# Respacing the Fourier steps of the last sequence in an eight-core encoder layer

## The chip, the cores and the metric
One Trainium2 chip, all 8 cores, one launch. Each core works on two prompt sequences of its own (2048 tokens each) and on a quarter (2048 tokens) of one sample sequence of 8192 tokens. The metric is the device time of the slowest core in microseconds (us). The core profiled here is core 5, the slowest of the profiled execution.

## The reference, cut to what matters
```
h = h + W_out( sig(g_a) * W_ao(WinGQA(rope(q),rope(k),v)) + sig(g_f) * W_f(Re FFT2_group(u)) )
    with [q|k|v|u|g_a|g_f] = RMSNorm(h) @ W_in
h = h + W_down(relu(RMSNorm(h) @ W_up)^2)
final RMSNorm

def fourier_mix(u):
    ug = u.astype(float32).reshape(B, L, 4, 128)
    f = fft2(ug, axes=(1, 3), norm="ortho").real
```
The transform over the length L is what the change touches. For the sample sequence L = 8208 = 108 x 76. It is computed in two stages: first 76 transforms of 108 points (steps "A"), then, after a trip through device memory, transforms of 76 points with twiddles (steps "B"). Every core needs only its own rows of the result, so a third kind of step ("C") picks them out of the assembled frame.

## The kernel before, in words
**Stages.** After a prologue the kernel runs `NS` = 12 stages of 512 tokens. Stages 0 to 3 are the first prompt sequence, 4 to 7 the second, 8 to 11 the sample. A stage is: gates and the two branch projections (L1459, L1470 for attention, L1475 for Fourier, which reads `fT`), the output projection (L1484, L1493), norm and transposes, the up-projection (L1510) with the next stage's attention mixed in (L1154, L1183), and the down-projection (L1523).

**Slots.** The down-projection of a stage is 64 slots (`PTS` = 64): two column halves of 32 slots, each slot four matmuls of 128x512 (L1523). Behind each slot the tensor engine may run steps of the *other* sequences' preparation; the table `fill`, written out by hand with calls of `spread(steps, p0, p1)`, says which. Step k of n goes to position p0 + (p1 - p0)*k // n; position p is slot p % 64 of stage p // 64. So 320 to 383 is stage 5, 384 to 447 stage 6, 448 to 511 stage 7. The same table orders the steps on ScalarE, VectorE, GpSimd and on SP, the queue that issues most DMAs: each engine walks through the slots in order, and SP puts one 512 KB weight chunk (`load_chunk`, L1064) behind every fourth slot. The ring of weight chunks holds seven.

**The sample transform `FS`.** It has 76 A steps, 60 B steps and 20 C steps.
- A (L627): one matmul of 108x110 by 512 columns on a `ucs` buffer. A buffer holds four steps' data and there are five; `sp_uc` (L696) loads them (432 KB each), the first five at position 353, each further one once the last step on its buffer has run. The result is copied by ScalarE on even and VectorE on odd steps (`evacuate`, L825 and L933) and stored four steps at a time to `y_s` (L556).
- B (L645): 12 groups of five steps (`cuts` gives 2, 4, then ten or so of 4 or 5 frequencies). A group reads one `yb` buffer; there are two. The buffers lie on the `ucs` ones and the frame on the `yas` ones, so when the last A step is done SP stores the last rows, waits until all stores have landed, and then loads groups 0 and 1 (`sp_yb`, L707, two DMAs per group). Group j + 2 is loaded when the last step of group j has run. A group of 5 frequencies is 10 rows by 76 partitions, 760 runs of 1 KB.
- C (L657): four 512-column matmuls, evacuated to `souts` and stored by GpSimd (L989) to `fT_scr`. Stage 8 loads them as its `fT` (L1567) at the end of stage 7.

B and C steps take turns on PSUM banks 4 to 7 (`RFF`). Attention of the next stage uses banks 2 to 7 up to the end of the up-projection, and its last normalisation on VectorE (L1225, L1228) frees banks 4 and 5.

**Around the stage boundary** SP waits for the final norm (L1720), stores `yp` (L1575), waits for that store to land, loads the next residual rows (L1539), and only then goes on with weight chunks.

Of the kernel before, what the change touches and what calls it, by code (L numbers as in the profile page):

```python
# [169 lines left out]
def build_program():  # L170
# [56 lines left out]
    A = Arena(nc, SB_BASE, SB_END)  # L227
# [231 lines left out]
    FS = Fourier("fs", 2, NA_S, NB_S, NBO_S, KC_S, fa_s, SPS, TB_s, S_tb[2], [(0, NA_S)], u_s, y_s)  # L459
# [11 lines left out]
    def spread(steps, p0, p1):  # L471

        at = [p0 + (p1 - p0) * k // len(steps) for k in range(len(steps))]
        for k, s in enumerate(steps):
            if s[0] == "K":
                j = steps.index(("P", s[1], 0))
                if at[j] // PTS > at[k] // PTS:
                    at[k:j] = [at[j] // PTS * PTS] * (j - k)
        for p, s in zip(at, steps):
            fill.setdefault((p // PTS, p % PTS), []).append(s)  # L480
# [6 lines left out]
    spread(tile_slots(*segs[2])[:1], 256, 257)  # L487
    spread(tile_slots(*segs[2])[1:], 261, 352)
    spread([("F1", FS, segs[2][1])], 353, 354)
    spread(FS.of("A"), 362, 414)  # L490
    spread(FS.of("B"), 448, 484)
    spread(FS.of("C"), 486, 500)

    def stat(i, c):
        j = (i % 8) * 3 + c
# [1310 lines left out]
```

## Time and profile before
| | us |
|---|---|
| median of 3 runs | 3206.01 |
| lowest and highest of them | 2985.97, 3285.67 |
| the profiled execution, time | 2999.59 |
| the profiled execution, span of core 5 | 2998.1 |
| spans of the other cores in it | 2959.1 to 2989.9 |

The span is read against the profiled execution's own time, which is 1.5 us more. The three runs of the same program lie 10% apart; the rows below are all of the one profiled execution.

### The profile page before, as it was taken

To read this page: it belongs to the slowest core of one execution; us is meant where nothing else is said; L and a number is where in the kernel's file an instruction comes from. 1 tells how busy PE (TensorE), PEld (TensorE's weight loads), DVE (VectorE), ACT (ScalarE), POOL (GpSimd) and SP (SyncE) were. 2 spreads that over 40 slices of the span, in tenths; PEclk is the share of its full clock that TensorE was granted. 3 is DMA by queue.
4 is the path that set the end of the run, shared out by engine and by line. 5 is a ranking of instruction groups with operands and counts; after the bars stand their busy time and mean duration, and the time that the engine had idled before them with its cause. 6 is when DMAs were issued, how large, how long until landed. Compare 5 with 4: busy or idle time off the path is not lost.

```text
span 2998.1 us, 50350 instructions; the slowest of 8 cores (2959.1 to 2998.1 us)
## 1 busy us (share of the span) xinstructions
PE 2710.9 (90%) x16357; PEld 1339.9 (45%) x16357; DVE 1364.7 (46%) x1902; ACT 1079.0 (36%) x2108; POOL 604.0 (20%) x712
## 2 busy tenths in 40 slices
PE   5644588999999999999999999999889999999998
PEld 4421244544554544443554444444334444444453
DVE  3323245456446436346554634634524625345241
ACT  3322134444444334134454433424313424143230
POOL 2532222212222112012331211201111202012100
PEclk9875699999999999999999999999999999999997
DMA  8997698664664574665565567475576464464642
GB/s 185 219 170 154 182 200 214 207 226 148 209 230 141 181 244 144 186 217 166 198 230 177 167 189 251 152 269 190 145 150 210 153 206 154 155 225 141 204 150 96
DMA packets 191145, 557.25 MB, mean 186 GB/s; under 512 B 39109, under 2 KB 61501, under 8 KB 189891
## 3 DMA queue, kind: packets, MB, share of 16 engines
q1 hardware_dynamic: 172063, 481.73, 50.5%
q0 software_dynamic: 15664, 60.58, 10.1%
q10 hardware_dynamic: 3168, 11.72, 1.0%
q8 instruction: 143, 2.34, 0.3%
q14 instruction: 107, 0.88, 0.1%
HBM read 501.41 MB, written 105.11 MB: 202 GB/s over the span
## 4 chain that ended last, share of the span: by engine, by line
PE 74%; DMA 7%; DVE 4%; issue 2%; ACT 1%; SPq 0%; DVEq 0%; ACTq 0%; POOLq 0%
PE ps L1523 20%; PE ps L1510 17%; PE ps L1459 10%; PE ps L588 4%; PE ps L1493 4%; PE ps L1470 3%; PE ps L1475 3%; PE ps L595 2%; PE ps L1183 2%; DMA sb<-wup_bf 2%; DMA sb<-y_s 1%; PE ps L1484 1%; PE ps L1444 1%; PE ps L577 1%; PE ps L1154 1%
## 5 line engine op out<-in xcount | busy, mean ns | idle before, releaser
L1523 PE MATMUL ps<-sb,sb 128*128 128x512 bf16 x3072 | 753.0, 388 | 0.2
L1510 PE MATMUL ps<-sb,sb 128*128 128x512 bf16 x2688 | 609.1, 380 | 10.8 <-DMA sb<-wup_bf 10.8
L1523 PEld LDWEIGHTS ps<-sb,sb 128*128 128x128 bf16 x3072 | 293.4, 99 | 329.4 <-issue 54.7
L1510 PEld LDWEIGHTS ps<-sb,sb 128*128 128x128 bf16 x2688 | 260.9, 98 | 326.5 <-issue 18.8
L1711 DVE TENSOR_TENSOR sb<-sb 128x512 bf16<-128x512 f32 x384 | 266.0, 716 | 282.2 <-ACT sb L1651 279.1
L1651 ACT ACTIVATE sb<-ps 128x512 f32<-128x512 f32 x384 | 225.4, 598 | 402.7 <-PE ps L1510 365.2
L1459 PE MATMUL ps<-sb,sb 128*128 128x512 bf16 x1536 | 351.3, 382 | 17.8 <-PEq L1249 17.8
L1241 POOL TENSOR_TENSOR sb<-sb,sb 128x512 bf16<-128x512 bf16 x184 | 210.7, 1164 | 644.8 <-ACT sb L1192 644.8
L1694 DVE TENSOR_TENSOR sb<-ps,sb 128x512 f32<-128x512 f32 x192 | 131.5, 690 | 335.7 <-PE ps L1470 316.4
L1728 POOL TENSOR_TENSOR mT<-sb,sb 128x512 bf16<-128x512 f32 x96 | 121.3, 1264 | 777.9 <-DVE sb L1694 777.9
L1685 DVE TENSOR_TENSOR sb<-ps,sb 128x512 f32<-128x512 f32 x192 | 130.9, 688 | 306.3 <-PE ps L1523 258.4
L1459 PEld LDWEIGHTS ps<-sb,sb 128*128 128x128 bf16 x1536 | 151.3, 99 | 203.0 <-issue 25.9
L1632 ACT ACTIVATE sb<-ps,sb 128x512 f32<-128x512 f32 x192 | 129.7, 687 | 304.1 <-PE ps L1459 302.5
L588 PE MATMUL ps<-sb,sb 128*128 128x512 bf16 (+1 forms) x784 | 193.7, 392 | 2.0 <-DVE sb L904 1.8
L1225 DVE RECIPROCAL sb<-sb 128x512 f32<-128x512 f32 x48 | 160.9, 3353 | 5.0
L1192 ACT ACTIVATE sb<-ps 128x512 bf16<-128x512 f32 x280 | 151.7, 599 | 7.5 <-PE ps L1154 7.3
L1610 ACT ACTIVATE xn<-sb 128x1024 bf16<-128x1024 f32 x48 | 50.1, 1044 | 276.9 <-DVE sb L1685 276.9
L798 ACT ACTIVATE sb<-ps 128x512 bf16<-128x512 f32 (+1 forms) x98 | 58.5, 597 | 224.7 <-PE ps L588 212.8
L854 DVE SCALAR_TENSOR_TENSOR sb<-sb,sb,sb 128x1024 bf16<-128x1024 f32 (+1 forms) x99 | 133.5, 1349 | 10.3
L1493 PE MATMUL ps<-sb,mT 128*128 128x512 bf16 x576 | 130.2, 379 | 0.0
L588 PEld LDWEIGHTS ps<-sb,sb 128*128 128x128 bf16 (+1 forms) x784 | 76.5, 100 | 100.3 <-issue 19.3
L1470 PE MATMUL ps<-sb,sb 128*128 128x512 bf16 x384 | 101.6, 388 | 14.2 <-DMA sb<-fT_scr 7.7
(133 smaller groups left out, 2767.6 us busy)
## 6 DMA issues: line engine op xcount, KB each, us to landing
sb<-wup_bf SPq DMA_DIRECT2D x192, 512.0 KB, 4.1
sb<-wdn_bf SPq DMA_DIRECT2D x192, 512.0 KB, 3.7
sb<-wg_bf SPq DMA_DIRECT2D x96, 512.0 KB, 5.8
sb<-xsr SPq DMA_DIRECT2D x81, 512.0 KB, 5.5
sb<-xp SPq DMA_DIRECT2D x64, 512.0 KB, 6.6
sb<-waf_bf SPq DMA_DIRECT2D x48, 512.0 KB, 6.8
sb<-wout_bf SPq DMA_DIRECT2D x48, 512.0 KB, 4.9
yp<-sb SPq DMA_DIRECT2D x32, 512.0 KB, 4.2
```

Source lines behind the costliest of these rows:

```text
L588: ins = e.matmul(b.tile[0:nu, :], lhsT=xt[:, kt, 0:nu], rhs=Wu[:, kt, :], start=(kt == 0), stop=(kt == 7))
L854: e.scalar_tensor_tensor(out=xns[i % 3][0:n, :], in0=xst[i % 4][0:n, :], scalar=stat(i, 2)[0:n, :], in1=g1b[0:n, :], op0=ALU.mult, op1=ALU ...
L1192: e.activation(out=pts[(2 * j + h) % 4][:, :], in_=b.tile[:, :], func=AF.Exp, scale=0.125).then_inc(b.free, 1)
L1225: e.reciprocal(out=t1[:, :], in_=t1[:, :]).then_inc(S_rcp.sem, 1)
L1241: e.tensor_tensor(out=p_, in0=p_, in1=mk, op=ALU.mult).then_inc(S_mask.sem, 1)
L1459: ins = e.matmul(b.tile[:, :], lhsT=chunk("g", st, c, kt * 256 + off, 128), rhs=xnT[:, :, kt, :], start=(kt == 0), stop=(kt == 7))
L1470: ins = e.matmul(b.tile[:, :], lhsT=chunk("af", st, c // 2, (c % 2) * 512 + g * 128, 128), rhs=aT[:, g, :], start=(g == 0), stop=(g == 3))
L1493: ins = e.matmul(b.tile[:, :], lhsT=mT[:, c, t * 128:(t + 1) * 128], rhs=chunk("out", st, c // 2, (c % 2) * 1024 + hf * 512, 512), start=( ...
L1510: ins = e.matmul(b.tile[:, :], lhsT=chunk("up", st, f // 2, kt * 256 + (f % 2) * 128, 128), rhs=xnT[:, :, kt, :], start=(kt == 0), stop=(k ...
L1523: ins = e.matmul(b.tile[:, :], lhsT=actT[:, i * 4 + f, t * 128:(t + 1) * 128], rhs=chunk("dn", st, hf * 8 + i, f * 512, 512), start=(i == ...
L1651: e.activation(out=relus[f % 4][:, :], in_=b.tile[:, :], func=AF.Relu).then_inc(b.free, 1)
L1711: e.tensor_tensor(out=actT[:, f, :], in0=relus[f % 4][:, :], in1=relus[f % 4][:, :], op=ALU.mult).then_inc(S_sqr.sem, 1)
```

## The change
Only the positions of `FS`'s steps change. A starts four slots earlier, B starts in the last 30 slots of stage 6 and is spread over 66 slots where it had 36, C is spread over 18 slots where it had 14.

```diff
     spread(tile_slots(*segs[2])[:1], 256, 257)
     spread(tile_slots(*segs[2])[1:], 261, 352)
     spread([("F1", FS, segs[2][1])], 353, 354)
-    spread(FS.of("A"), 362, 414)
-    spread(FS.of("B"), 448, 484)
-    spread(FS.of("C"), 486, 500)
+    spread(FS.of("A"), 358, 414)
+    spread(FS.of("B"), 418, 484)
+    spread(FS.of("C"), 486, 504)
```

## Rows read from the trace of the kernel before
**Rows 1.** The page: its first line, and the chain that ended last by line.
```profile
span 2998.1 us, 50350 instructions; the slowest of 8 cores (2959.1 to 2998.1 us)
...
PE ps L1523 20%; PE ps L1510 17%; PE ps L1459 10%; PE ps L588 4%; PE ps L1493 4%; PE ps L1470 3%; PE ps L1475 3%; PE ps L595 2%; PE ps L1183 2%; DMA sb<-wup_bf 2%; DMA sb<-y_s 1%; PE ps L1484 1%; PE ps L1444 1%; PE ps L577 1%; PE ps L1154 1%
```
**Rows 2.** Waits of TensorE, 2136 to 2270 us: sum, times, longest (us).
```profile
PE ps L645 <- DMA sb<-y_s: 18.5, 10, 3.6
PE ps L645 <- DVE sb L1228: 4.2, 1, 4.2
PE ps L1470 <- DMA sb<-fT_scr: 2.9, 1, 2.9
```
**Rows 3.** Chain in order of time, stages 5 to 7: start us, us, what.
```profile
1768.33 15.35 DMA uc_s<-u_s
...
1980.58 29.36 PE ps L1523 x136
...
2149.79 9.16 DMA sb<-y_s
...
2165.11 7.03 DMA sb<-y_s
...
2172.28 0.66 PE ps L645 x20
...
2173.81 0.50 PE ps L645 x20
...
2175.17 0.35 PE ps L645 x10
...
2176.22 9.54 DMA sb<-y_s
...
2191.14 6.93 DMA sb<-y_s
...
2202.14 10.81 DMA sb<-y_s
```
**Rows 4.** Timeline of TensorE, stage 7: start us, us, what.
```profile
2159.74 1.88 PE L1523 MATMUL ps<-sb,sb 128*128 128x512 bf16 x4
...
2172.78 1.02 PE L1523 MATMUL ps<-sb,sb 128*128 128x512 bf16 x4
...
2208.92 1.42 PE L1523 MATMUL ps<-sb,sb 128*128 128x512 bf16 x4
```
**Rows 5.** Windows: length, busy PE, PEld, DVE, ACT, POOL, clock, DMA share, GB/s.
```profile
1985.00:2000.00 15.00, 15.00 (x71) 6.77 (x70) 0.00 (x0) 0.00 (x0) 0.00 (x0) 1.00 0.76 213
...
2150.00:2216.00 66.00, 47.52 (x601) 24.82 (x601) 12.00 (x28) 10.08 (x25) 0.00 (x0) 0.87 0.93 170
2216.00:2248.00 32.00, 32.00 (x155) 13.56 (x154) 6.61 (x10) 5.95 (x10) 12.36 (x23) 1.00 0.43 132
```
**Rows 6.** The DMA view, 2150 to 2216 us: packets by size.
```profile
DMA packets 8231, 11.24 MB, mean 170 GB/s; under 512 B 399, under 2 KB 7204, under 8 KB 8225
```
**Rows 7.** Timeline of SP's queue, end of stage 6: start us, us, what.
```profile
1982.03 0.30 SPq L556 DMA_DIRECT2D y_s<-ya_s  x1
1987.13 2.62 SPq L707 DMA_DIRECT2D sb<-y_s  x4
...
2020.63 0.48 SPq L1064 DMA_DIRECT2D sb<-waf_bf  x1
```
**Rows 8.** Timeline of TensorE, end of stage 5 and start of stage 6.
```profile
1783.81 0.65 PE L627 MATMUL ps<-uc_s,sb 108*110 108x512 bf16 x1 [4.31 <-DMA uc_s<-u_s]
1784.25 1.91 PE L1523 MATMUL ps<-sb,sb 128*128 128x512 bf16 x4
...
1810.95 0.39 PE L627 MATMUL ps<-uc_s,sb 108*110 108x512 bf16 x1 [2.08 <-DMA uc_s<-u_s]
...
1838.65 1.87 PE L1470 MATMUL ps<-sb,sb 128*128 128x512 bf16 x4 [3.02 <-DMA sb<-waf_bf]
```
**Rows 9.** The page's DMA issues: the stores behind C; median us to landing.
```profile
fT_scr<-sout POOLq DMA_DIRECT2D x12, 128.0 KB, 2.6
```

## The prediction
> **What bounds the kernel now.** I read the page first, then the chain of waits in order of time around stages 5 to 8, then TensorE's own waits, its timeline and SP's timeline there, and last the DMA shares by window. The page says that TensorE's matmuls carry the chain, and that the `y_s` loads hold about 1% of it [rows 1]. The whole of that 1% lies in one place, stage 7's down-projection: ten B groups each start with a wait for their `y_s` load, 18.5 us in sum [rows 2]. The reader is to see there why. A down-projection slot is 136 matmuls in 29.36 us, so 0.863 us for four [rows 3]. A group of five B steps costs 0.66 + 0.50 + 0.35 = 1.5 us of TensorE [rows 3]. With 60 steps over 36 slots a group has 3 slots, 2.6 us, so TensorE wants a new group every 4.1 us. The loads can't follow: from the issue to the landing they took 9.16, 7.03, 9.54, 6.93 and 10.81 us, mean 8.7, to which the first of the two issues adds 0.6, so L = 9.3 us [rows 3].
>
> The DMA engines say the same. In 2150 to 2216 us they are 0.93 busy at only 170 GB/s [rows 5]; 7204 of 8231 packets are short [rows 6]. In 2216 to 2248 us, almost all 4 KB weights, they move 132 GB/s at a share of 0.43 [rows 5]: 0.43 x 32 x 16 = 220 us of engine time for 4.22 MB, about 1030 packets, 0.21 us each. So of the 0.93 x 66 x 16 = 982 us, the 1027 long packets take 219 and a short one takes 763/7204 = 0.106 us. A full group of 760 runs is then 760 x 0.106/16 = 5.0 us of all sixteen engines, a weight chunk 128 x 0.21/16 = 1.7 us. Per group of 3 slots that is 5.0 + 0.75 x 1.7 = 6.3 us against TensorE's 4.1. In this phase the DMA engines are the bound.
>
> **B in stage 7, the part removed.** The ten waits are 18.5 us [rows 2]. Behind five of them the granted clock fell (0.87 over the phase [rows 5], that is time at 1.2 instead of 2.4 GHz): a slot then reads up to 1.88 us where an undisturbed one reads 1.02 [rows 4]. Nine slots, from the one at 2159.74 to the one at 2208.92, stand above it by 5.9 us together, and the B steps between them by 1.4. Removed: 18.5 + 7.3 = **25.8 us**.
>
> **B over 66 slots, what stays.** A group has 5.5 slots: 4.75 + 1.5 = 6.3 us. First way: the load of group j + 2 is issued behind group j's last step and is needed six step distances later, 6.6 slots and one group's steps, 5.7 + 1.5 = 7.2 us. A wait shortens the next one, so it is (L - 7.2)/2 = (9.3 - 7.2)/2 = 1.0 us per group. (The same form for the kernel before gives (9.3 - 4.6)/2 = 2.3, against 1.85 measured and 0.7 of clock.) Second way: DMA demand is 5.0 + 1.375 x 1.7 = 7.3 us against 6.3, again 1.0. Groups 0, 1 and 6 are ahead: 6 is loaded across the stage boundary, under the whole front of stage 7. Nine groups are left, 9 x 1.0 = **+9.3 us** with the rounding of the terms (1.03 each). Waits this short were in general not followed by a lower clock. Lower end 0 (a load of 7.2 us or less, as the rows of 7.03 and 6.93 show to be possible), upper end 9 x 2.6 = 23.2, where each wait stays as it is now.
> The Trainium skill's page "DMA: Bandwidth & Descriptors", section "Anatomy of one DMA", fits a transfer as 2.0 us and its bytes over 436 GB/s. For a group's 778,240 bytes that is an estimate of 3.8 us and would leave no wait, 9.3 us off this sum, but it would leave hardly any in the kernel before either, where ten are measured, so the rows decide.
>
> **The first B step, a new wait.** The last A step stays at position 413. B's first comes five slots later, 4.3 us, at 1980.6 + 4.3 = 1984.9 us of the old time. The `y_s` trip isn't over: SP issues the last store at 1982.03 and, waiting for it to land, the loads only from 1987.13 [rows 7]. Group 0 has 2 frequencies, 304 runs, 2.0 us of the engines; a full group's best case was 0.6 + 6.9 = 7.5 us with 5.0 of them transfer, so some 2.4 are fixed and group 0 lands near 1987.1 + 4.4 = 1991.5. TensorE waits about 6.5 us. A wait of 4.31 us in stage 5 was followed by slots of 1.91 [rows 8]; three slots and the steps between them lost 3.2 us at the lower clock. Together **+9.7 us**. In the kernel before the front of stage 7 hid all this. Ends: 1989.8 (when SP has issued all four) gives a 4.9 us wait; a load of 15.35 us, as one of `uc_s` took in stage 5 [rows 3], gives 1987.1 + 15.4 - 1984.9 = 17.6.
> Queued behind this B step on TensorE is the whole down-projection; ScalarE and VectorE only wait for its evacuations, and SP's weight chunks are seven ahead.
>
> **B's PE work** is the same 60 steps, moved; 28 of them lie in stage 6. Nothing is saved.
>
> **The bank wait.** VectorE's L1228 frees the bank of the second B step of stage 7 late, 4.2 us [rows 2]. The turn of banks is the same after 28 steps (28 is a multiple of four), but the second step now stands one slot later, with some step time: **-1.1 us**.
>
> **A.** 36 steps instead of 33 fall into stage 5. There the chain hangs on `uc_s` loads, and the last of them releases step 32 at 1810.95 [rows 8]. The order and number of loads don't change, so this release stays, while step 32 now stands at slot 381 instead of 383, with two slots and three steps more behind it: 1.7 + 0.65, take **+2.0 us** (ends -1, if the earlier issue lands earlier, and +5, if the four slots taken from the first loads are simply lost). The slots between positions 358 and 362 only turn into a longer wait at 1783.81.
>
> **C.** Its last step moves from 499 to 503, 8 slots or 6.9 us before the end. Evacuation and a store of 2.6 us [rows 9] fit in. The `fT` wait of 2.9 us [rows 2] stays, as SP reaches that load only when the down-projection is over. Without that margin the cost would be the overshoot, 1 to 3 us. **0.**
>
> **Sum.** -25.8 + 9.3 + 9.7 - 1.1 + 2.0 = **-5.9 us**. The span of 2998.1 becomes 2992.2, and with the 1.5 us around it 2993.7. On the median of the runs shown, 3206.01, the same 0.2% would be 3200; that median is 6.4% above the profiled execution, and my figure is for the latter's level.
>
> **Rival 1, the loads keep pace.** With less work per microsecond a load may need only its shortest time, 7.5 us or less, and the nine waits vanish: 2993.7 - 9.3 = **2984.4**. For it: two of five loads took 7 us even under a share of 0.93. Against: both estimates of the demand exceed TensorE's period.
> **Rival 2, slower: contention stays.** The loads move into a stage that has DMA work of its own; right there the share is 0.76 already [rows 5], with groups 0 and 1 and late weight chunks. If each of the nine groups keeps a 2.6 us wait with its clock, the sum is 23.2 - 9.3 - 5.9 = +8.0, **3007.6**. It decides from 1.7 us per group on: (9.3 + 5.9)/9. Against it: the distance of the steps has nearly doubled.
> **Rival 3, a late branch weight.** Group 6's load stands in SP's queue just before the `yp` stores and, behind them, the third branch chunk. In stage 6 TensorE waited 3.02 us for that chunk, and the next four matmuls took 1.87 us [rows 8], about 5 us in all. In stage 7 it is issued at 2020.63 [rows 7] and wanted four channel steps and the gates of the fifth later than the stage's start, near 2034; with a landing time of 6 to 7 us that leaves 7 to spare. Only if the stores take more than 7 us longer, this gives 2993.7 + 5 = **2998.7**. By the skill's same page, section "Queues, rings and completion order", one queue's descriptors are consumed in ring order; group 6's own 5.0 us would then be all that is added, less than the 7.
>
> **How the numbers follow.** The forecast 0.50, rival 1 0.20, rival 2 0.20, rival 3 0.10. Its own range, from the ends of the terms (not all at once), is 2980 to 3010. No case is near 2%, which is 60 us and about what a measurement of this kernel can tell: within 2% 0.94, faster 0.03, slower 0.03 for disturbances. The range I give must also hold a median of runs, and three runs of one unchanged program lay between 2985.97 and 3285.67; it therefore starts at 2965 (the lowest of them less 20) and ends at 3290.
>
> **What would show it.** In the new profile: one wait of 5 to 8 us for `y_s` at the first B step in stage 6, followed by a lower clock; nine waits of about 1 us, none before group 6; a DMA share of 0.9 or more in both B phases; the L1228 wait near 3 us; stage 7's down-projection near 92 us instead of 122. Wrong would be: `y_s` waits of under 3 us in sum behind the first (rival 1), of over 15 (rival 2), or a first wait over 13 us, which alone would use up the gain.

## The result, and the profile after

| us | before | after |
|---|---|---|
| median of 22 runs each | 3068.57 | 2986.06 |
| lowest, highest | 2985.97, 3428.61 | 2976.01, 3413.03 |
| span of the slowest core in the profiled execution | 2998.1 (core 5) | 2977.0 (core 0) |

The changed kernel takes 0.9977 of the time of the kernel before, 95% interval [0.9966, 0.9987]: 0.23% or 7 us faster, a small gain clear of its uncertainty and well inside 2%. (Executions of either kernel are at times disturbed by several per cent; the ratio leaves those out, the medians of all runs do not.)

The two profiled executions differ by 21 us in the span of the slowest core, more than the ratio allows. The mean span of the eight cores differs by 7.6 us (2975.4 and 2967.8); the rest is how far the slowest core stands above that mean, 22.7 us before and 9.2 us after. So both traces are also read core by core. The stretch that matters runs from the end of the last tile matmul in stage 5 (L588) to the first Fourier projection of stage 8 (L1475); the cuts are the first gate matmul (L1459) and the first down-projection matmul (L1523) of each stage. Means of the eight cores, worked out from TensorE's timelines, with what the prediction's terms come to in each part (28 of 60 B steps move from one down-projection to the other; 7.7 us is an estimate from TensorE's timeline of after, where a step adds 0.24 to 0.32 us between two slots, and less in the first group):

| us | before | after | difference | predicted |
|---|---|---|---|---|
| tail of stage 5 (A steps) | 46.9 | 48.3 | +1.4 | +2.0 |
| front of stage 6, to its down-projection | 129.1 | 132.2 | +3.1 | 0 |
| down-projection of stage 6 | 67.0 | 86.8 | +19.8 | 7.7 + 9.7 + 4.1 = +21.5 |
| front of stage 7 | 126.1 | 126.1 | 0 | 0 |
| down-projection of stage 7 | 121.6 | 91.2 | -30.4 | -7.7 - 25.8 - 1.1 + 5.2 = -29.4 |
| start of stage 8 | 7.6 | 7.9 | +0.3 | 0 |
| sum | 498.3 | 492.6 | -5.7 | -5.9 |

The page of after answers to [rows 1]; `y_s` has moved to the end of the line.
```profile
span 2977.0 us, 50350 instructions; the slowest of 8 cores (2952.6 to 2977.0 us)
...
PE ps L1523 19%; PE ps L1510 17%; PE ps L1459 10%; PE ps L588 4%; PE ps L1493 3%; PE ps L1470 3%; PE ps L1475 3%; PE ps L595 2%; PE ps L1183 2%; DMA sb<-wup_bf 2%; PE ps L1484 1%; PE ps L1444 1%; PE ps L1154 1%; PE ps L577 1%; DMA sb<-y_s 1%
```
TensorE's waits of after on core 0, first 1942 to 2130 us (stage 6's down-projection), then 2110 to 2270 us (stage 7's), against [rows 2]: sum, times, longest.
```profile
PE ps L645 <- DMA sb<-y_s: 9.0, 3, 6.6
...
PE ps L1470 <- DMA sb<-fT_scr: 4.3, 1, 4.3
PE ps L645 <- DVE sb L1228: 3.2, 1, 3.2
PE ps L645 <- DMA sb<-y_s: 2.4, 3, 1.8
```
Where these stand, in TensorE's timeline of after, core 0: start us, us, what, and the wait ahead of it.
```profile
1842.16 1.87 PE L1470 MATMUL ps<-sb,sb 128*128 128x512 bf16 x4 [2.76 <-DMA sb<-waf_bf]
...
1994.24 0.26 PE L645 MATMUL ps<-sb,sb 76*128 76x20 bf16 x4 [6.57 <-DMA sb<-y_s]
1994.46 1.86 PE L1523 MATMUL ps<-sb,sb 128*128 128x512 bf16 x4
...
2009.13 0.41 PE L645 MATMUL ps<-sb,sb 76*128 76x40 bf16 x10 [1.12 <-DMA sb<-y_s]
...
2029.30 0.40 PE L645 MATMUL ps<-sb,sb 76*128 76x40 bf16 x10 [1.29 <-DMA sb<-y_s]
...
2163.23 0.49 PE L645 MATMUL ps<-sb,sb 76*4 76x40 bf16 x10 [3.22 <-DVE sb L1228]
...
2186.88 0.41 PE L645 MATMUL ps<-sb,sb 76*128 76x40 bf16 x10 [1.82 <-DMA sb<-y_s]
```
The new wait at the first B step is 6.57 us and the first two slots behind it take 1.86 and 1.87 us where 1.02 is normal. The group waits are short, five on this core where the forecast had nine, and the slots behind them read 1.02: none of them was followed by a lower clock. SP's queue shows why the first step waits: the last store at 1984.62, the loads from 1989.18 on, as in [rows 7], and TensorE at slot 418 at 1987.7.
```profile
1984.62 0.30 SPq L556 DMA_DIRECT2D y_s<-ya_s  x1
1989.18 2.54 SPq L707 DMA_DIRECT2D sb<-y_s  x4
```
The windows of after against [rows 5] (columns as there): parts of the B phases of stages 6 and 7.
```profile
2015.00:2035.00 20.00, 18.49 (x198) 9.60 (x198) 6.33 (x13) 5.97 (x12) 0.00 (x0) 1.00 0.97 231
...
2163.00:2200.00 37.00, 34.40 (x374) 17.79 (x375) 7.82 (x18) 5.53 (x14) 0.00 (x0) 0.96 0.94 213
```
The DMA engines are as busy as before, but TensorE now works 34.4 of 37 us, where it was 47.5 of 66, and its granted clock is 0.96 instead of 0.87. What is left of the lower clock here stands at the start of the window, behind the wait of 3.22 us for VectorE (0.77 in 2163 to 2170 us, 1.00 behind that).

### The profile page after: what moved, and what is told of

It reads as the page before. It is cut to its first block, busy times and chain, and to the rows that moved or that the text cites. A ratio compares the mean times of both kernels' runs of the same rounds, so it can differ in the third digit from the quotient of the medians.

```text
span 2977.0 us, 50350 instructions; the slowest of 8 cores (2952.6 to 2977.0 us)
## 1 busy us (share of the span) xinstructions
PE 2690.1 (90%) x16357; PEld 1333.3 (45%) x16357; DVE 1365.1 (46%) x1902; ACT 1078.4 (36%) x2108; POOL 602.8 (20%) x712
## 4 chain that ended last, share of the span: by engine, by line
PE 73%; DMA 6%; DVE 5%; issue 2%; ACT 1%; SPq 0%; DVEq 0%; ACTq 0%; POOLq 0%
PE ps L1523 19%; PE ps L1510 17%; PE ps L1459 10%; PE ps L588 4%; PE ps L1493 3%; PE ps L1470 3%; PE ps L1475 3%; PE ps L595 2%; PE ps L1183 2%; DMA sb<-wup_bf 2%; PE ps L1484 1%; PE ps L1444 1%; PE ps L1154 1%; PE ps L577 1%; DMA sb<-y_s 1%
## 5 line engine op out<-in xcount | busy, mean ns | idle before, releaser
L1523 PE MATMUL ps<-sb,sb 128*128 128x512 bf16 x3072 | 745.8, 383 | 0.2
L1510 PE MATMUL ps<-sb,sb 128*128 128x512 bf16 x2688 | 609.5, 380 | 8.5 <-DMA sb<-wup_bf 8.5
L1523 PEld LDWEIGHTS ps<-sb,sb 128*128 128x128 bf16 x3072 | 288.8, 98 | 316.1 <-issue 18.2
L1459 PE MATMUL ps<-sb,sb 128*128 128x512 bf16 x1536 | 350.3, 381 | 17.1 <-PEq L1249 17.0
L1685 DVE TENSOR_TENSOR sb<-ps,sb 128x512 f32<-128x512 f32 x192 | 131.2, 688 | 268.7 <-PE ps L1523 220.6
L1459 PEld LDWEIGHTS ps<-sb,sb 128*128 128x128 bf16 x1536 | 150.9, 98 | 200.8 <-issue 22.9
L588 PE MATMUL ps<-sb,sb 128*128 128x512 bf16 (+1 forms) x784 | 192.7, 390 | 2.3 <-DVE sb L904 1.8
L588 PEld LDWEIGHTS ps<-sb,sb 128*128 128x128 bf16 (+1 forms) x784 | 76.4, 100 | 100.4 <-issue 19.4
L772 ACT ACTIVATE junk<-sb 128x1024 bf16<-128x1024 f32 (+1 forms) x99 | 103.8, 1049 | 31.5 <-DMA sb<-xp 19.6
```

The costliest lines, as they stand in the source:

```text
L588: ins = e.matmul(b.tile[0:nu, :], lhsT=xt[:, kt, 0:nu], rhs=Wu[:, kt, :], start=(kt == 0), stop=(kt == 7))
L1459: ins = e.matmul(b.tile[:, :], lhsT=chunk("g", st, c, kt * 256 + off, 128), rhs=xnT[:, :, kt, :], start=(kt == 0), stop=(kt == 7))
L1510: ins = e.matmul(b.tile[:, :], lhsT=chunk("up", st, f // 2, kt * 256 + (f % 2) * 128, 128), rhs=xnT[:, :, kt, :], start=(kt == 0), stop=(k ...
L1523: ins = e.matmul(b.tile[:, :], lhsT=actT[:, i * 4 + f, t * 128:(t + 1) * 128], rhs=chunk("dn", st, hf * 8 + i, f * 512, 512), start=(i == ...
```

## The experiments

All are compared with the kernel before; times by stretch are means over eight cores in one execution, in the parts of the table above. "Front 6" is the front of stage 6, "down 6" and "down 7" are the down-projections; "ys" the `y_s` waits in them. The sum also holds the front of stage 7 and the start of stage 8, which differ by about 1 us at most over the runs. The means are of one execution each, and e3_c, whose edit was expected to cost nothing and whose ratio shows nothing, differs from before by 1.9 us in the sum: smaller differences between two rows are not told apart by this table.

| run | ratio [95%] | tail 5 | front 6 | down 6 | down 7 | sum | ys 6 | ys 7 |
|---|---|---|---|---|---|---|---|---|
| before | | 46.9 | 129.1 | 67.0 | 121.6 | 498.3 | 0 | 16.8 |
| the change | 0.9977 [0.9966, 0.9987] | 48.3 | 132.2 | 86.8 | 91.2 | 492.6 | 9.8 | 3.3 |
| e1_a | 1.0021 [1.0005, 1.0037] | 48.0 | 131.8 | 66.6 | 121.4 | 501.4 | 0 | 16.0 |
| e2_b | 0.9967 [0.9950, 0.9984] | 46.3 | 128.9 | 86.1 | 93.2 | 488.7 | 9.4 | 2.6 |
| e3_c | 1.0006 [0.9992, 1.0019] | 47.6 | 129.2 | 67.0 | 121.8 | 500.2 | 0 | 17.1 |
| e8_a359 | 1.0011 [0.9999, 1.0023] | 46.7 | 131.2 | 67.4 | 122.6 | 502.1 | 0 | 16.9 |
| e4_b424 | 0.9962 [0.9947, 0.9976] | 47.4 | 128.0 | 82.9 | 95.3 | 487.5 | 7.7 | 5.0 |
| e12_b424_490 | 0.9977 [0.9965, 0.9989] | 47.1 | 129.4 | 80.0 | 99.0 | 489.4 | 5.8 | 5.4 |
| e5_3buf | 0.9973 [0.9957, 0.9988] | 47.3 | 128.9 | 66.7 | 114.8 | 492.2 | 0 | 11.4 |
| e6_3buf_wide | 0.9967 [0.9954, 0.9979] | 47.2 | 132.4 | 86.7 | 87.9 | 488.4 | 8.8 | 0 |
| e7_3buf424 | 0.9948 [0.9932, 0.9964] | 47.2 | 129.3 | 82.4 | 94.8 | 488.3 | 7.2 | 4.7 |
| e9_noload | 0.9919 [0.9895, 0.9942] | 46.8 | 128.2 | 66.8 | 95.5 | 470.9 | 0 | 0 |
| e10_layout | 1.0021 [1.0007, 1.0035] | 53.4 | 125.5 | 73.4 | 119.7 | 506.1 | 0 | 15.8 |
| e11_layout424 | 0.9992 [0.9977, 1.0006] | 52.9 | 125.9 | 88.5 | 96.8 | 497.8 | 6.4 | 5.5 |
| e13_64part | profile only | 47.2 | 128.5 | 66.8 | 109.9 | 486.3 | 0 | 10.1 |
| e14_128part | profile only | 47.2 | 128.1 | 67.5 | 102.2 | 478.9 | 0 | 3.3 |
| e15_128long | profile only | 47.4 | 128.3 | 66.6 | 99.0 | 474.9 | 0 | 1.7 |

**The parts of the change, one at a time.**
```diff
-    spread(FS.of("A"), 362, 414)
+    spread(FS.of("A"), 358, 414)
```


> The kernel before with the A steps alone moved (358 to 414); B and C as before. Theory: the earlier and more numerous A steps of stage 5 only cost, since the uc_s loads release them. From the last tile matmul of stage 5 to the gates of stage 6 it takes 1.7 us more than in the kernel before (there 47.0 us in the mean of the cores), and the third branch chunk's wait in stage 6 grows, so that the front of stage 6 takes up to 2.8 us more (129.1 before). Stages 6 and 7 behind that as before. In all +2 to +5 us, ratio 1.0005 to 1.0015. Rival: A has no part in the longer front of stage 6, which is scatter between executions: front 129 us, in all +2 us or less. Second rival: A's earlier start is what allows the rest, a gain of 1 us or more by itself.


A alone costs 3.1 us by stretch (+1.1 in the tail, +2.7 in the front of stage 6), as expected, and the ratio's interval lies above 1, with its centre above the 1.0005 to 1.0015 that were expected. On core 7, the slowest, the branch chunk's wait is 3.9 us and A steps now also wait for `ya` buffers (TensorE's waits, 1765 to 1860 us):
```profile
PE ps L1470 <- DMA sb<-waf_bf: 3.9, 1, 3.9
PE ps L627 <- ACT ya_s L825: 1.8, 2, 1.0
```
```diff
-    spread(FS.of("B"), 448, 484)
+    spread(FS.of("B"), 418, 484)
```


> The kernel before with the B steps alone moved (418 to 484); A and C as before. Theory: all of the gain is B's. Stage 6's down-projection takes 20 us more (7.7 us of B steps, 6.5 us first wait, 2.3 us lower clock, 2 to 3 us group waits), stage 7's 30.6 us less, and without A's part the sum is -9 to -10 us, ratio 0.9965 to 0.9970, better than the changed kernel's 0.9977. Rival: A's part is not separable, as the first B step waits for the A steps' stores in any case, and the ratio is that of the changed kernel, 0.9977.


-9.6 us by stretch, and the ratio's centre is below the change's own. The gain is B's. That A's part takes a third of it back (3.1 of 9.6 us) is what the stretches say; the ratio's interval overlaps the change's.
```diff
-    spread(FS.of("C"), 486, 500)
+    spread(FS.of("C"), 486, 504)
```


> The kernel before with the C steps alone moved (486 to 504). Theory: nothing; C's last step ends 6.9 us before the down-projection does and its stores fit in. Stage 7's down-projection as before (121.6 us in the mean of the cores), the fT wait 2.8 us, ratio 1.000 within 0.001. Rival: the later stores delay the fT load, the wait grows by 1 us or more and the time by as much.


As the theory had it: down 7 is 121.8, the ratio 1.0006 with 1 inside. Of the stretch's +1.9, 0.7 stands in the tail of stage 5, which C does not touch, and 0.8 at the start of stage 8, where the `fT` wait is 3.3 against 2.8; it is 3.3 in e2_b too, where C stands as before, so this is scatter.

**Why A made the front of stage 6 longer.**
```diff
-    spread(FS.of("A"), 362, 414)
+    spread(FS.of("A"), 359, 414)
```


> The kernel before with the A steps alone moved, from 359 instead of the change's 358. Step 35, the last on its buffer, then falls into stage 6 instead of the last slot of stage 5, and with it one 432 KB uc_s load, which in the change stands in SP's queue just ahead of the yp stores. Theory: that load is what made the front of stage 6 longer (131.8 us with A alone from 358, against 129.1 before), so it is back to 129 to 129.8, while the tail of stage 5 still takes 0.5 to 1 us more. Rival: the front is longer because the A steps bunch the loads and stores of stage 5, whatever the last one does: 131 us or more.


The front stays at 131.2, and the ratio, 1.0011 [0.9999, 1.0023], is hardly clear of 1. The theory of the one load ahead of the stores falls. What holds over the runs is the grouping: with A from 362 and the old layout the front takes 128.0 to 129.4 us in eleven profiles, with A from 358 or 359 it takes 131.2 to 132.4 in four. The wait for the branch weight chunk (L1470) goes the same way, 1.2 to 2.6 us in the eleven and 3.8 to 4.6 in the four. Which of the bunched loads and stores delays it stays open.

**Where the first B step stands.**
```diff
-    spread(FS.of("B"), 448, 484)
-    spread(FS.of("C"), 486, 500)
+    spread(FS.of("B"), 424, 484)
+    spread(FS.of("C"), 486, 504)
```


> A as before, B from 424 to 484 (six slots later than in the change, one slot per step), C over 486 to 504. Theory: the first B step's load has landed by then, so its wait of 6.6 us and the lower clock behind it (2.3 us) are gone but for 1 us or so; the groups stand 5 slots apart instead of 5.5, and with loads of 8.8 us their waits are (8.8 - 6.6)/2 = 1.1 us for nine groups, 10 us in all instead of 4.8. Against the kernel with B alone moved that is -8.9 + 5 = -4 us, ratio 0.9950 to 0.9957. Rival: the loads lengthen with the density as in the kernel before (9.3 us and more, some waits with a lower clock), the nine waits cost 15 us, and nothing or less is left of the shorter first wait: ratio 0.997.


The forecast for the first wait holds, 1.5 us in the mean of the cores, and the one for the sum does not: against e2_b it is 1.2 us, not 4, and the ratio's centre is 0.9962 instead of 0.9950 to 0.9957. Timeline of core 6:
```profile
1981.97 0.25 PE L645 MATMUL ps<-sb,sb 76*128 76x20 bf16 x4 [1.51 <-DMA sb<-y_s]
...
1997.34 0.49 PE L645 MATMUL ps<-sb,sb 76*128 76x40 bf16 x10 [4.67 <-DMA sb<-y_s]
```
The first wait is 1.5 us, but group 2's load, which can only be issued behind group 0, is now the late one. Taking the first wait away hands it on.
```diff
-    spread(FS.of("B"), 448, 484)
-    spread(FS.of("C"), 486, 500)
+    spread(FS.of("B"), 424, 490)
+    spread(FS.of("C"), 491, 506)
```


> A as before, B 424 to 490, C 491 to 506, two buffers. B keeps the change's distance of 1.1 slots and starts six slots later. Theory: against B 424 to 484 (487.5 us from the last tile matmul of stage 5 to the first Fourier projection of stage 8) the group waits in stage 7 fall by about 2 us: 485.5 us, ratio 0.995 to 0.996. C's last step ends 5.2 us before the down-projection, still enough for its stores. Rival: the fT load of stage 8 is now late and gives the 2 us back.


A miss, 489.4 us instead of 485.5. Against e4_b424, down 6 falls by 2.9 and down 7 grows by 3.7: two more B steps, nothing less to wait for (5.4), and a bank wait of 5.1 us instead of 3.1, as other steps now meet VectorE's L1228. 1.1 slots per step are no better than 1.0 here.

**Two buffers or too little transfer rate.** Both kernels get a third `yb` buffer in memory that is free by then, so that group j + 3 is loaded behind group j.
```diff
     SPS = fourier_space(TR2, "s", None, 2 * KC_S, 2, 5)
+    SPS[2].append(nc.alloc_sbuf_tensor_at("yb_third", [128, 2 * KC_S, 512], BF16, offset=WR.cur))
+    assert WR.cur + 2048 * KC_S <= TR.base
```


> The kernel before in all positions, with a third yb buffer for the sample transform (in memory that is free by then), so that group j + 3 is loaded behind group j. Theory: in stage 7 the DMA engines are the bound, 6.3 us per group of loads and weights against 4.1 us of TensorE, so a third buffer saves only the one load that is made ahead, 6 us, and stage 7's down-projection takes about 115 us instead of 121.6 (mean of the cores); y_s waits still 10 us or more; ratio 0.998. Rival: the wait is the latency of a load, 9.3 us from issue to landing, against 4.6 us of distance; with a third buffer the distance is 8.7 us, the waits are near 2 us in sum with no lower clock, and stage 7's down-projection takes about 99 us; ratio 0.9925.


114.8 us against 115 for the theory and 99 for the rival. With the steps as dense as before, a longer lead only saves the load that it makes ahead: here the rate of the transfers is the bound, not the time that a single one takes to land.


> The changed kernel (A 358 to 414, B 418 to 484, C 486 to 504) with a third yb buffer. Theory: with steps this far apart the loads fall behind by under 1 us per group, 4 to 5 us in each of the two stages; one load made ahead in each stage covers that, and the group waits (6.9 us in the mean of the cores of the changed kernel, beside the first wait of 6.2) go to 2 us or less; the first wait stays. From the last tile matmul of stage 5 to the first Fourier projection of stage 8 it takes 487 to 488 us instead of 492.6; ratio 0.995 to 0.997. Rival: the DMA engines are so full here too that a buffer changes nothing lasting: waits of 5 us or more, ratio 0.9977 as for the changed kernel.


With the change's positions the same buffer clears stage 7: no `y_s` wait is left there on any core, and down 7 is 87.2 to 88.6 us. In stage 6 the first wait stays (5.5 us in the mean), and with it 3.3 us of others, where 2 or less were expected. By stretch 488.4, just past the 487 to 488 expected; the ratio is as expected.


> A as before, B 424 to 484, C 486 to 504, third yb buffer: the candidate for the best. Theory: the first wait is short (1.5 us on the core looked at with two buffers) and the group waits, 11 us with two buffers, fall by a load per stage to about 3 us. Same stretch as above: 480 us against 487.5 with two buffers and 498.3 in the kernel before; ratio 0.9935 to 0.995. Rival: at one slot per step demand (7.1 us per group) exceeds TensorE's 5.7 by so much that a buffer only postpones the waits: 484 us or more, ratio 0.996.


By stretch the theory misses (488.3 instead of 480; the rival's 484 or more). Its ratio, 0.9948, has the lowest centre of the kernels that compute everything, but its interval overlaps those of e4_b424 and e6_3buf_wide, and by stretch the three are equal (487.5, 488.4, 488.3). The cores divide: in the same execution core 0 has no `y_s` wait in stage 7 and core 3 has three, at nearly the same share of busy DMA engines. One window of core 0 and of core 3, columns as in [rows 5]:
```profile
2160.00:2170.00 10.00, 10.00 (x126) 5.63 (x125) 2.65 (x6) 1.63 (x4) 0.00 (x0) 1.00 1.10 229
```
```profile
2160.00:2170.00 10.00, 7.45 (x95) 4.12 (x96) 1.23 (x3) 1.24 (x3) 0.00 (x0) 1.00 1.08 176
```
Full engines move 229 GB/s on one core and 176 on another. The mix of packets is nearly the same (2150 to 2170 us: 2416 short ones of 2927 on core 0, 1774 of 2201 on core 3), so that already speaks against a fixed price per packet. Why the cores are served unevenly stays open.

**What all the waits are worth.** Groups 2 to 11 are not loaded, and the B steps read the first two groups' buffers again.
```diff
+        if F.long and j >= 2:
+            return
-        k0, n = F.cuts[j], F.cuts[j + 1] - F.cuts[j]
+        k0, n = F.cuts[j], 5 if F.long else F.cuts[j + 1] - F.cuts[j]
-                e.wait_ge(s_.sem, s_.after(j // n_ * 2 + 1))
+                e.wait_ge(s_.sem, s_.after(1 if F.long else j // n_ * 2 + 1))
```


> The kernel before in all positions, but only the first two y_s groups are loaded (five frequencies each, under the front of stage 7), and B groups 2 to 11 read those buffers again: ten loads of 760 short packets are left out, so the sample outputs are not the reference's. What the waits for them are worth in all. Theory: 16.8 us of waits (mean of the cores) and about 7.3 of lower clock behind them: stage 7's down-projection takes 121.6 - 24 = 97.5 us, ratio 0.992, and that is the most that any spacing of the steps could win. Rival: part of the down-projection's excess is not the loads' (bank waits, evacuations, weight chunks): 102 us or more.


Down 7 is 95.5 us, 26.1 less than before, and the ratio 0.9919. So these loads cost some 0.8% of the time, and a new spacing of the B steps can win no more than that by way of their waits.

**The price of a load: short packets?**
```diff
-    y_s = scratch("y_s", [2 * KA_S, NB_S, 512])
+    y_s = scratch("y_s", [NB_S, 2 * KA_S, 512])
...
-        in_=F.y_scr[2 * k0:2 * (k0 + n), p0:p1, :].rearrange("m b c -> b m c")
+        in_=F.y_scr[p0:p1, 2 * k0:2 * (k0 + n), :]
...
+        if F.long:
+            e.dma_start(out=F.y_scr[4 * c:4 * c + 4, :, :].rearrange("b m c -> m b c"),
+                        in_=F.yas[c % 3][0:2 * F.ka, :, :]).then_inc(F.S_ya[c % 3].sem, 16)
+            return
```


> The kernel before in all positions, with y_s laid out [76, 110, 512] instead of [110, 76, 512]: the loads of a B group become runs of 10 KB per partition, the stores behind the A steps runs of 1 KB instead of 4 KB. Bytes as before. Theory: the number of short packets is the price. Group loads fall from 5.0 us of the sixteen engines to 2.5 or less, under TensorE's 4.1 us: y_s waits near 0 to 3 us and stage 7's down-projection 97 to 101 us. Each of the 19 stores takes 2.9 us of the engines instead of 1.5, eight of them in stage 5's tail, ten in stage 6's down-projection, where the A steps wait already: tail 5 to 8 us longer (46.9 before), stage 6's down-projection 3 to 8 us longer (67.0), the front of stage 6 up to 3. In all -5 to -12 us, ratio 0.996 to 0.998. Rival: the bytes are the price (170 GB/s is all that these transfers get beside seven other cores): y_s waits stay above 10 us and the ratio is 1.00 or above.


This is where my account of the price falls. The DMA view of this kernel on core 5, 2150 to 2190 us,
```profile
DMA packets 1583, 6.82 MB, mean 171 GB/s; under 512 B 210, under 2 KB 210, under 8 KB 1200
```
its window, columns as in [rows 5],
```profile
2150.00:2190.00 40.00, 27.56 (x327) 14.18 (x328) 9.02 (x19) 5.88 (x15) 0.00 (x0) 0.87 0.81 171
```
and the DMA view of the kernel before, same stretch and core:
```profile
DMA packets 5183, 7.07 MB, mean 177 GB/s; under 512 B 243, under 2 KB 4542, under 8 KB 5179
```
4542 short packets have become 210, and the rate is the same. The waits stay (15.8 against 16.8 us). The stores, now in 1 KB runs, cost what was expected: 6.5 us in the tail, 6.4 us in down 6. The front of stage 6, expected to be up to 3 us longer, is 3.6 us shorter; its wait for the branch weight chunk is 0.2 us instead of 2.0. In all the kernel is not faster but slower, 1.0021 [1.0007, 1.0035].


> The same layout with A as before, B 424 to 484, C 486 to 504. Theory: with the group loads at half their price the B steps wait hardly at all in either stage (y_s waits 12.8 us with the old layout, now 3 or less), but the stores still cost what they cost in the A phases: against the layout alone a gain of no more than 3 us, as there is little left to win in stage 7. Rival: the loads in stage 6 stay late because of the weight chunks queued beside them, and it is slower than the layout alone.


ys 6 and 7 together are 11.9 us, not 3: the theory had the same wrong price in it. Against e10_layout the step positions win 8.3 us by stretch, where 3 at most were expected, and not much less than with the old layout (10.8).

**The price of a load: the partitions it writes.** A group's load fills partitions 0 to 63 with one DMA and 64 to 75 with another. The three kernels load groups 0 and 1 as e9_noload does; for the later ones each issues one DMA of 655 KB:
```diff
e13_64part:   640 runs of 1 KB into yb, partitions 0 to 63
+        k0, n = F.cuts[j], 5 if F.long else F.cuts[j + 1] - F.cuts[j]
...
+        for ri in range(1 if F.long and j >= 2 else 2):
...
e14_128part:  640 runs of 1 KB into a spare tile of 128 partitions
+            e.dma_start(out=spare[j % 2][:, :, :],
+                        in_=F.y_scr.rearrange("m b c -> (m b) c")[r0:r0 + 640, :].rearrange("(a p) c -> p a c", p=128)
e15_128long:  the same with "(p a) c -> p a c", 5 KB in one piece per partition
```


> The kernel before in all positions; groups 0 and 1 are loaded with five frequencies, and each later group only into partitions 0 to 63 (ten runs of 1 KB each, 655 KB in one DMA, without the second DMA of 12 partitions), so rows 64 to 75 are old and the sample outputs are not the reference's. Baseline for the next run. With 640 instead of 760 runs of 1 KB: theory (the partitions written are the bound, 655 KB at about 200 GB/s is 3.3 us and more beside the weights): y_s waits of 8 to 14 us in the mean of the cores, stage 7's down-projection 108 to 116 us. Rival (the second DMA is what is slow): waits under 4 us, 100 us or less.

> As the run before, but each later group's 640 runs of 1 KB go into a spare tile over all 128 partitions (five per partition), which nobody reads; TensorE waits for them all the same and reads the first groups' buffers. Same bytes, same runs, one DMA. Theory (partitions): the load ends 2 us or more sooner, y_s waits 0 to 4 us, stage 7's down-projection 96 to 101 us (95.5 with no loads at all). Rival (the rate that the core gets from memory, or the number of runs): as with 64 partitions, within 3 us.

> As the run before, with 5 KB in one piece per partition instead of five runs of 1 KB. Theory: length of the runs adds little: within 2 us of the run before. Rival (both the runs' length and the partitions count): 3 us or more below it, near 95.5 us.


Same bytes, same number of runs, one DMA each: from 64 to 128 partitions the `y_s` waits fall from 10.1 to 3.3 us and down 7 from 109.9 to 102.2, just past the expected 96 to 101 (107.2 to 113.2 over the cores against 97.8 to 105.7, no overlap). Window 2150 to 2190 us of core 6, and the same stretch's DMA issues (count, size, median us to landing) of the weight chunks, which are the same in both, first in e13_64part and then in e14_128part:
```profile
2150.00:2190.00 40.00, 30.14 (x418) 16.61 (x424) 7.07 (x19) 7.22 (x18) 0.00 (x0) 0.96 0.83 193
...
sb<-wdn_bf SPq DMA_DIRECT2D x5, 512.0 KB, 6.5
```
```profile
2150.00:2190.00 40.00, 35.35 (x521) 20.55 (x529) 10.60 (x25) 8.41 (x21) 0.00 (x0) 0.96 0.70 226
...
sb<-wdn_bf SPq DMA_DIRECT2D x6, 512.0 KB, 4.8
```
A higher rate at a lower share of busy engines. The packet records of the two traces say it for each 1 KB packet (6400 per core between the first and the last B step of stage 7): into 64 partitions a packet takes 78 to 82 ns in the mean of a core, with medians of 75 to 85 ns; into 128 it takes 54 to 57 ns, with a median of 46 ns on every core. So a packet of the same size holds an engine longer in e13_64part, and the difference reads as time spent waiting. Three things beside the number of partitions differ in e14_128part, and no run separates them: its source is one contiguous piece where e13_64part reads ten, its target is a spare tile that TensorE never reads, and the partitions added are all in the upper half.

Long runs on top give another 3.2 us in the mean (99.0), past the 2 us of the theory and into the rival's 3 us or more. With one execution each and overlapping cores (96.6 to 105.2 against 97.8 to 105.7) that is weak evidence.

Of the 26.1 us that all the loads cost, 11.7 go when each group's second DMA is dropped (121.6 to 109.9, with 6400 runs of 1 KB instead of 7448), 7.7 with the partitions, 3.2 with the run length, and 3.5 stay with 655 KB per group in any form tried. Whether the 11.7 us are the 14% of the runs or the second DMA of 12 partitions as such was not tested. The Trainium skill, page "SBUF — State Buffer", section "Door 1: The DMA port swizzle", says that partitions 0 to 63 reach only half of the memory's ports, and measures 196 GB/s for 1 MiB into 64 partitions and 328 into 128. The order is the same here; the row's 193 GB/s is not the same quantity, as it has the weights in it, which go to 128 partitions. That it is ports and not another property of the lower half, no run here separates.

## Why the prediction was right or wrong

**The number on record, wrong as a statement on the time before.** The step that failed is the last one of the sum. It gave -5.9 us or -0.2%, and the measured ratio is -0.23%. But the step "on the median of the runs shown ... the same 0.2% would be 3200; ... my figure is for the latter's level" set 2993.7 beside a time of 3206.01, of which it reads as 6.6% less. What the runs showed is no such gain: 7 us by the ratio, and medians of 3068.57 and 2986.06 over 22 runs. A forecast of a fifth of a per cent should have been carried to the time that was given, or the two levels told apart in the record. The range had to be stretched to 3290 for the same reason, and tells nothing of the change; its own range for the likeliest case, 2980 to 3010, held the measured median.

**B in stage 7, the part removed: right.** 25.8 us forecast, for core 5; with no loads at all 26.1 us vanish in the mean of the cores. One reading was off without touching the sum: the lower clock stands behind four of the ten waits, not five (the granted clock is 0.50 to 0.54 behind those of 2.33, 1.91, 2.00 and 3.58 us, and 1.00 behind the one of 2.16).

**The first B step: right in place and size, its meaning incomplete.** 6.5 us forecast, 6.0 in the mean of the cores (5.5 to 6.6); the lower clock behind it cost 2.3 us on core 0, 3.2 forecast. Not foreseen: placing the step later saves little, since the wait moves on to group 2.

**B over 66 slots: somewhat too dear, and for a wrong reason.** 9.3 us forecast; measured 9.8 - 6.0 = 3.8 in stage 6 and 3.3 in stage 7, 7.1 in all. That the transfers' rate is the bound, and not the time that a single one takes, is shown by the third buffer. But the step "a short one takes ... 0.106 us" is refuted: the number of short packets can fall to a twentieth with the waits and the rate nearly unchanged. It rested on 0.21 us for a 4 KB packet, read in a stretch without these loads; beside them, in stage 7 of the kernel before on core 5, the records have 0.318 us for one of 4 KB and 0.092 us for one of 1 KB in the mean, so neither is a fixed price. The figure of 5.0 us per group served only because it had been divided back out of the same rate. A part of what makes the loads slow is where they write: 7.7 of the 26.1 us went when the same runs were spread over 128 partitions. The estimate of 3.8 us goes by the Trainium skill, page "DMA: Bandwidth & Descriptors", section "Anatomy of one DMA", whose fit is for DMAs issued by GpSimd; these are issued by SP, and the rows of 6.93 to 10.81 us were rightly preferred.

**The bank wait: right.** 4.2 to 3.2 us on every core, forecast -1.1.

**A: the term was mis-sized.** "+2.0 us": the tail of stage 5 took 1.4 more, but the front of stage 6 another 3.1 that the sum didn't have. So the term measured 4.5 where 2.0 stood, and the front of stage 6 was put at nothing without a reason. Rival 3 named the mechanism, a late branch weight, and put it in stage 7, where nothing happened (126.1 us in both); the waits for that weight in stage 6 grew from 2.0 to 4.6 us in the mean. It was the A steps, not B's loads, that delayed it: 4.1 us with A alone moved, 2.6 with B alone. What in the bunched A steps does it stays open.

**C: right.** No cost.

**The sum** is near the measured value in part because errors cancel: the front of stage 6 (+3.1) was left out, while the two down-projections (1.7 and 1.0 us) and the tail (0.6) were each counted too dear. That it came within 0.2 us is luck; the terms missed by 0.6 to 3.1 us.

**Rivals.** Rival 1 (no group waits) did not come; it takes a third buffer, and then only in stage 7. Rival 2 (waits as before) did not either: 7.1 us over nine groups is 0.8 each, under the 1.7 at which it would have decided.

## What to carry to other kernels

When a double-buffered load sits between dense steps, spacing the steps helps only until the first step meets the round trip through memory; moving that step moves the wait, and what lies ahead of it (here A's earlier start) can take back a part of what is won, here a third. Before a price per packet is put into a sum, look whether the same engines reach a higher rate elsewhere in the same trace, and ask what distinguishes the transfers: size of run, partitions written, neighbours. The arrangement with the lowest ratio takes C from the change, spreads B from 424, leaves A where it was, and adds the third buffer: 0.9948 [0.9932, 0.9964], clear of the change's 0.9977 [0.9966, 0.9987]. That it is better than the same without the third buffer, 0.9962 [0.9947, 0.9976], is not shown.

## What the runs showed of the hardware that was not expected

- A load of 655 KB in 1 KB runs is clearly faster into a tile of 128 partitions than into 64: 226 against 193 GB/s over 40 us with the weights in it, at a DMA share of 0.70 against 0.83. A 1 KB packet took 54 to 57 ns instead of 78 to 82 in the mean, so its time is no fixed price, and a high share of busy DMA engines is no proof that the engines themselves are the bound.
- Runs of 1 KB or of 10 KB made hardly a difference for loads into 64 and 12 partitions (177 and 171 GB/s, waits of 16.8 and 15.8 us), and 5 KB runs at most a small one into 128 (102.2 and 99.0 us, one execution each). For stores from 110 partitions, 1 KB instead of 4 KB runs cost 6 us in each of two phases (tail 5 and down 6 of e10_layout, which also lays the target out anew).
- Full DMA engines moved 229 GB/s on one core and 176 on another in the same 10 us of the same program (e7_3buf424, stage 7); why is open.
